# The seventh value unit of the memory between output units, the eighth behind the queries, small products spread

### What is the reference?

```
xn = rmsnorm(x);  z = xn @ w_in                 # q, k, v of 12 heads, u of the state space model
mixed = [rmsnorm(dilated_attention(q, k, v)), rmsnorm(ssm(u))]
h = x + mixed @ w_out                           # units "O"
kv = rmsnorm(mem) @ w_xkv                       # keys: units "MK", values: units "MV"
q = rmsnorm(rmsnorm(h) @ w_xq)                  # units "XQ"
h = h + softmax(q k^T / 16) v @ w_xo            # units "XO"
y = h + conv_ffn(rmsnorm(h))                    # units "UP", "DN"
```

### What does the change do?

The panel order becomes: two output panels, the last value panel, two output panels, the query panels. Value unit 6 runs after the fourth output unit, value unit 7 takes the place that 6 had, and the place of 7 stays empty. The products of the sample group, so far two lumps of 16 calls, go four at a time behind the last four matmul calls of another unit. The pieces of value unit 5 are put between the products of the short attention.

```diff
@@ -126,16 +126,21 @@
 
     def square(kind, name):
         out = []
-        for j in range(4):
+        for j in range(2 if kind == "O" else 4):
             p = panel(name, j)
             out += [(kind, 2 * j + ct, ct, None, (p,)) for ct in range(2)]
         return out
 
     for j in range(X - 1):
         units += memory_values(j)
-    units += square("O", "w_out")
+    outputs = square("O", "w_out")
+    last = memory_values(X - 1)
+    units += outputs + last[:1]
+    for j in range(2, 4):
+        p = panel("w_out", j)
+        units += [("O", 2 * j + ct, ct, None, (p,)) for ct in range(2)]
     units += square("XQ", "w_xq")
-    units += memory_values(X - 1)
+    units += last[1:]
     units += square("XO", "w_xo")
     for f in range(NF):
         p = panel("w_up", f)
@@ -987,6 +992,8 @@
             for k in range(KT):
                 taken(act, unit_of(kind, k))
                 nc.scalar.activation(sqh[:, k], hT[:, k], ACT.Square).then_inc(n_sq, 1)
+                if kind == "O" and k == 3:
+                    memory_values(6)
 
         squares("O")
 
@@ -1006,7 +1013,7 @@
             if j:
                 query_root(j - 1)
         query_root(X - 1)
-        memory_values(6)
+        memory_values(7)
         for h in range(X):
             act.wait_ge(xs_m, h + 1)
             nc.scalar.activation(Px[:, h], bank[HEAD_BANK[h]][:, 0:NMEM], ACT.Exp,
@@ -1014,7 +1021,6 @@
         act.wait_ge(xm_m, 1)
         nc.scalar.activation(Pxm[:], Pxm[:], ACT.Exp, scale=XE ** -0.5, bias=xst[:, 1, X:X + 1],
                              accum_out=xst[:, 2, X:X + 1]).then_inc(xm_e, 1)
-        memory_values(7)
         for b in range(2):
             act.wait_ge(xs_t, b + 1)
             nc.scalar.activation(PTx[:, 2 * b:2 * b + 2], bank[CROSS_BANK[b]].rearrange("p (h m n) -> p h m n", h=2, m=2),
@@ -1839,17 +1845,17 @@
             pe.wait_ge(tz_c, 2)
             column_sums(bank[7][:, 0:NMEM], XMsq[:, 0:1], x_st)
 
-        def sample_additions(j):
+        def sample_additions(ghs):
 
             pe.wait_ge(us_ld, 16 * 2 * DT)
             pe.wait_ge(tz_c, 2)
-            wt = (WBR, WBI)[j]
-            for gh in range(GH):
-                for l in range(2):
-                    ins = nc.tensor.matmul(bank[6][64 * l:64 * l + 64, 16 + GH * j + gh:17 + GH * j + gh],
-                                           wt[64:P, gh, 64 * l:64 * l + 64], UTs[64:P, 2 * gh + l:2 * gh + l + 1],
-                                           start=True, stop=True)
-            if j:
+            for gh in ghs:
+                for j, wt in enumerate((WBR, WBI)):
+                    for l in range(2):
+                        ins = nc.tensor.matmul(bank[6][64 * l:64 * l + 64, 16 + GH * j + gh:17 + GH * j + gh],
+                                               wt[64:P, gh, 64 * l:64 * l + 64], UTs[64:P, 2 * gh + l:2 * gh + l + 1],
+                                               start=True, stop=True)
+            if ghs[-1] == GH - 1:
                 ins.then_inc(ls_p, 1)
 
         def state_outputs(a, half):
@@ -1871,7 +1877,7 @@
             if half:
                 ins.then_inc(y_p, 1)
 
-        steps = {MEM_AT: (memory_rows,), unit_of("V", 14): (sample_additions, 0), unit_of("VX", 2): (sample_additions, 1)}
+        steps = {MEM_AT: (memory_rows,)}
         assert not set(steps) & {at - n for at in Y_AT for n in range(2)}
         for y in range(2):
             for at, step in ((WB_AT, input_weights), (MZ_AT, impulses), (UT_AT, chunks), (L_AT, additions)):
@@ -1901,6 +1907,11 @@
                 main(i, range(4))
                 sum_pieces(i - 1)
                 main(i, range(4, KT))
+            elif i == unit_of("V", 14):
+                main(i, range(4))
+                for k in range(4, KT):
+                    main(i, range(k, k + 1))
+                    sample_additions(range(2 * k - 8, 2 * k - 6))
             else:
                 main(i)
             if (kind, g, ct) == ("K", 2, 0):
@@ -2069,9 +2080,10 @@
             for x, (g, at, n, _) in enumerate(MT[4 * b:4 * b + 4]):
                 ins = nc.tensor.transpose(bank[TM_BANK[b]][0:n, P * x:P * x + P], Sn[:, at:at + n], ident)
             ins.then_inc(m_tr, 1)
-        MV(5, range(2))
+        MV(5, range(1))
         pe.wait_ge(m_tc, 4)
         for g in range(G):
+            MV(5, range(g + 1, g + 2))
             tiles = [(k, n, vals) for k, (g_, _, n, vals) in enumerate(MT) if g_ == g]
             for y, (k, n, vals) in enumerate(tiles):
                 for h in range(H):
@@ -2086,12 +2098,12 @@
             for t in range(4 * b, min(6, 4 * b + 4)):
                 ins = nc.tensor.transpose(bank[(6, 4)[b]][:, P * (t % 4):P * (t % 4) + P], flat_a[:, P * t:P * t + P], ident)
             ins.then_inc(a_xp, 1)
-        MV(5, range(2, 5))
+        MV(5, range(4, 6))
         pe.wait_ge(m_ot, 1)
         for g in range(G):
             ins = nc.tensor.transpose(bank[5][:, P * g:P * g + P], Ot[:, g].rearrange("p l e -> p (l e)"), ident)
         ins.then_inc(m_t, 1)
-        MV(5, range(5, KT))
+        MV(5, range(6, KT))
         pe.wait_ge(m_sq, 1)
         nc.tensor.matmul(bank[3][:, 0:MIN], ones[:], sqm[:], start=True, stop=True).then_inc(m_st, 1)
 
@@ -2111,6 +2123,8 @@
 
             for k in range(KT):
                 main(unit_of(kind, k), range(6) if kind == "O" and k < MM else range(KT))
+                if kind == "O" and k == 3:
+                    MV(6)
 
         project("O")
 
@@ -2128,9 +2142,9 @@
             main(unit_of("XQ", 2 * j + 1))
             if j:
                 query_sums(j - 1)
-        MV(6, range(2))
+        MV(7, range(2))
         query_sums(X - 1)
-        MV(6, range(2, KT))
+        MV(7, range(2, KT))
 
 
         for h in range(X):
@@ -2146,7 +2160,6 @@
                     ins = nc.tensor.matmul(bank[5][32 * h:32 * h + 32, NMEM * y:NMEM * y + NMEM], QXM[:, 2 * h + e],
                                            keys[:, 2 * h + e], start=e == 0, stop=e == 1)
         ins.then_inc(xm_s, 1)
-        MV(7)
 
         for b in range(2):
             pe.wait_ge(xs_n, 2 * b + 2)
```

### What did one profiled run look like?

One profiled execution on the slowest core, in us unless ns is written; L12 is line 12 of the kernel. 1 busy time (PEld: TensorE's weight loads), 2 busy tenths in 40 slices (PEclk: granted clock), 3 DMA queues, 4 the chain that ended last, 5 costly groups with the idle time before them and its releaser, 6 DMA issues.

```text
span 462.5 us, 9154 instructions; the slowest of 8 cores (453.1 to 462.5 us)
## 1 busy us (share of the span) xinstructions
PE 452.6 (98%) x3590; PEld 398.6 (86%) x3590; DVE 278.8 (60%) x893; ACT 157.6 (34%) x387; POOL 53.9 (12%) x122
## 2 busy tenths in 40 slices
PE   7699999999999999999999999999999999999997
PEld 7588888887677678888788889988999999999997
DVE  0356497999878994853956334372367777774000
ACT  1235844313411252438273441244134333332000
POOL 0000039743030009200000000000000000000000
PEclk9889999999999999999999999999999999999999
DMA  7798000020243057959723339998488888855870
GB/s 177 210 302 301 4 0 2 0 92 1 92 164 131 3 183 81 202 133 318 294 92 103 140 94 314 329 336 331 151 290 291 278 282 283 284 190 161 278 279 26
DMA packets 18314, 83.52 MB, mean 181 GB/s; under 512 B 3052, under 2 KB 6236, under 8 KB 11072
## 3 DMA queue, kind: packets, MB, share of 16 engines
q1 hardware_dynamic: 16592, 81.04, 53.6%
q0 software_dynamic: 1536, 1.78, 2.6%
q10 hardware_dynamic: 144, 0.12, 0.1%
HBM read 80.61 MB, written 1.72 MB: 178 GB/s over the span
## 4 chain that ended last, share of the span: by engine, by line
PE 82%; DMA 9%; ACT 3%; DVE 2%; SPq 1%; issue 1%; DVEq 0%; ACTq 0%
PE pair L1740 65%; DMA W<-in_w_xq 5%; DMA W<-in_w_in 4%; PE pair L1696 3%; PE pair L1787 2%; ACT Sm L893 1%; DMA mask<-in_mask 1%; PE pair L1685 1%; PE pair L2167 1%; PE pair L1831 1%; PE pair L2139 1%; PE pair L2020 1%; PE pair L1979 1%; PE pair L1752 1%; PE pair L1869 0%
## 5 line engine op out<-in xcount | busy, mean ns | idle before, releaser
L1740 PE MATMUL pair<-W,XW 128*128 128x256 f32 x432 | 100.0, 386 | 3.2 <-DMA W<-in_w_in 3.2
L1740 PE MATMUL pair<-XW,W 128*128 128x258 f32 (+4 forms) x448 | 97.2, 369 | 1.7 <-DVE XW L1077 1.7
L1740 PE MATMUL pair<-XB,W 128*128 128x134 f32 x832 | 96.5, 277 | 0.6 <-DMA W<-in_w_xq 0.6
L1740 PEld LDWEIGHTS pair<-XB,W 128*128 128x128 f32 x832 | 95.8, 189 | 0.8 <-DMA W<-in_w_xq 0.8
L1740 PEld LDWEIGHTS pair<-W,XW 128*128 128x128 f32 x432 | 82.0, 193 | 16.5 <-DMA W<-in_w_in 3.6
L1740 PEld LDWEIGHTS pair<-XW,W 128*128 128x128 f32 x448 | 76.7, 189 | 17.3 <-issue 2.5
L1740 PE MATMUL pair<-A,W 128*128 128x134 f32 x352 | 40.5, 277 | 0.0
L1740 PEld LDWEIGHTS pair<-A,W 128*128 128x128 f32 x352 | 40.4, 189 | 0.0
L1054 ACT ACTIVATE cv<-UB,cols 128x134 f32<-128x134 f32 x44 | 21.8, 498 | 52.1 <-DVE UB L1620 43.1
L1134 DVE RECIPROCAL rs<-rs 128x258 f32<-128x258 f32 (+3 forms) x20 | 32.4, 1619 | 11.3 <-ACT rs L730 11.3
L1740 PE MATMUL pair<-XA,W 128*128 128x134 f32 x256 | 29.8, 277 | 0.0
(11 more groups left out here) (367 smaller groups left out, 578.8 us busy)
## 6 DMA issues: line engine op xcount, KB each, us to landing
W<-in_w_up SPq DMA_DIRECT2D x22, 1024.0 KB, 5.6
W<-in_w_down SPq DMA_DIRECT2D x16, 704.0 KB, 5.7
W<-in_w_in SPq DMA_DIRECT2D x9, 1024.0 KB, 4.9
W<-in_w_xkv SPq DMA_DIRECT2D x8, 1024.0 KB, 14.7
W<-in_w_out SPq DMA_DIRECT2D x4, 1024.0 KB, 5.1
W<-in_w_xq SPq DMA_DIRECT2D x4, 1024.0 KB, 12.6
W<-in_w_xo SPq DMA_DIRECT2D x4, 1024.0 KB, 21.7
stage<-in_xc SPq DMA_DIRECT2D x3, 1032.0 KB, 16.8
```

Of the source, the lines that this page charges most:

```text
L1740: ins = nc.tensor.matmul(out, *pairs[k], start=k == (6 if early else 0), stop=k == (5 if early else len(pairs) - 1))
```

### How long did it take before?

| | us |
|---|---|
| median of 3 runs | 465.78 |
| lowest and highest | 463.55, 465.80 |
| the profiled execution | 464.29 |
| its span, slowest core (core 6) | 462.5 |
| spans of the eight cores | 453.1 to 462.5 |
| TensorE busy in the span | 452.6 (98%) |
| TensorE weight loads | 398.6 (86%) |
| VectorE, ScalarE, GpSimd busy | 278.8, 157.6, 53.9 |

### What was predicted before the run?

TensorE, 98% busy, was taken as the bound. +3.65 - 0.5 (softmax) - 0.5 (small products) = about +2.6, with up to 1 us for the residual input: +3.0, 468.8 us; predicted 468.6, range 465.5 to 471.5.

### Did it help?

Run time went up by 2.0%.

The changed kernel takes 474.18 us (median of 5 runs), the kernel before, measured together with it, 465.01 us: ratio 1.0197, 95% interval 1.0165 to 1.0230, about 9.2 us slower. In some executions the four cores of one half of the chip, or one core, run clearly longer at a lower granted clock, and these are left out of every ratio (of the changed kernel one of the five, 498.49 us). The slowest core of the profiled execution (474.1 us) is now core 1 with a span of 472.3 us; the others take 460.5 to 468.6 us.

What follows compares the result with a forecast made beforehand.

Steps and rivals of the forecast that it cites:

- +3.15 for the emptied place: Eighth value unit gone from the cross attention's softmax: +3.65 us put in before the query units, only about 0.5 back.
- The value unit between the output units: Before the query units: 3.65 us of value work put in front of them costs about that much.
- The softmax: Cross attention: transposes still wait for VectorE, first pair about 2.6 us, second some 0.5 more; about 0.5 of 3.65 returns.
- The small products: Two lumps of 1.02 and 1.03 us: spread between wide matmuls, their weight loads hide partly, saving perhaps 0.5 us.
- The queue: Weight panels: fourth output panel waits for the second output unit, about 277.0 us, with the query panels behind it.
- the forecast's 303 to 304 us: Landing of the last query panel: the same 27.6 us of DMA work, begun about 4.9 us later less some pipelining.
- the old wait stays: Query units: panel lands at 303 to 304 us, TensorE ready at about 302.5; the existing wait for it remains.
- The residual input behind an output panel: Residual input, now issued behind an output panel: costs up to 1 us.
- Ready at the edge: Query units: TensorE was ready just before the last query panel landed at 299.77 us, so they run on the transfers' edge.

### Why was the prediction wrong?

Forecast were 468.6 us, 3 us slower, within 465.5 to 471.5. Measured were 474.18 us, 9.2 us slower. The sign was right, and of the reasons given the main one, value work taken from a place where it covered VectorE; the size was off by a factor of three, and the time lies outside the range. The main cause of the 9.2 us is idle time of TensorE that the new order opens, with a low clock behind it. It opens in three places: in front of the probabilities of the cross attention, at the last query panel and at the residual input. To this the spreading of the small products adds work and waits.

Undone one after the other, the parts are as follows. With the residual input issued early again the kernel was 7.8 us slower than the one before; with the spreading undone as well 5.6; with the last query panel also issued ahead of the caches 3.4. So the residual input carries some 1.4 us, the spreading 2.2, the late panel 2.2, and the emptied place in front of the probabilities 3.4. The intervals of neighbouring steps overlap, so the first three sizes are only as good as the stages that bear them out, and they hold for this order of undoing: in the changed kernel itself three cores waited 0.37 to 1.28 us for the last query panel, and the slowest, held up before by the residual input, did not wait for it at all. The forecast had +3.15 for the emptied place, nothing for the panel, -0.5 for the spreading and up to 1 for the residual input. The steps that failed are the spreading, in its sign, and the late panel, at nothing; the low clock behind waits was in none of its terms.

- The value unit between the output units was put at +3.65 us, since TensorE was busy there. That held: from the first output unit to the first query unit the cores took 14.8 us before, and 18.2 with the residual input issued early and the small products in lumps.
- The softmax was forecast to keep TensorE waiting about 2.6 us, with only 0.5 us of the 3.65 coming back. The wait was 2.64 us in all eight cores. Where the clock stayed up, the way from the scores to the first unit of the next projection (w_xo) took 15.9 us against 16.3, so 0.4 came back: this step was right. The step that was missing is the clock: in six of eight cores TensorE's granted clock fell from 1.0 to 0.5 behind that wait, and the work up to that unit took 1.2 to 1.6 us longer still. Ten unused matmul calls in the gap kept the clock up in all eight. The Trainium skill, "TensorE: Matmul & The Clock Gate", section "What's actually happening", describes such a gate, half rate or full rate by how busy the array has lately been; the trace agrees, with 0.50 as its lower level.
- The small products were forecast to save 0.5 us, as weight loads would be hidden between wide matmuls. This step failed in its sign. Each group of sixteen small instructions behind one wide call cost 0.2 us more than the same work in lumps, 0.8 us in all; the pieces of the fifth value unit cost 1.3 us, of which some 0.65 us are longer waits of TensorE for ScalarE. Alone, the spreading made the kernel 3.9 us slower. Why a group costs more than a lump no run tells.
- The queue was read rightly in part: the fourth output panel waits for the second output unit, and the query panels wait behind it. Missed was that the last query panel then goes into the slot of the second output panel and waits for the fourth output unit, 7.6 us after the start of the first one; in the changed kernel it was issued 8.4 to 12.4 us after that start, against 4.4 to 5.1 before. The landing came out near the forecast all the same (29.7 to 30.9 us after that start; the forecast's 303 to 304 us is 30.4 to 31.4). As the way to it left out the slot, that is luck in part.
- The step "the old wait stays" failed. Landing at 303 to 304 us with TensorE ready at 302.5 leaves a wait of 0.5 to 1.5 us by the forecast's own figures, and its sum has nothing for it. With the spreading undone and the residual input early the wait for the last query panel was 1.1 to 2.95 us on five cores (0.4 to 0.7 before), and the longest one cost 6 us with the low clock behind it. With the panel also issued ahead of the caches, no core waited for it. The Trainium skill, "DMA: Bandwidth & Descriptors", section "Queues, rings and completion order", says that each DMA engine takes its descriptors in ring order. The trace agrees: behind the caches the panel landed after 29.6 to 32.1 us and the first cache after 21.5 to 25.2; ahead of them the panel after 20.9 to 25.2 and the cache after 23.8 to 27.9.
- The residual input behind an output panel was given up to 1 us. On the slowest core it was a wait of 2.72 us and then an output and a value unit at half clock, 24.2 us from the first output unit to the first query unit, where six cores took 18.6 to 18.9. It did not add up to 5.6 us in the kernel's time, though: with the residual input issued early again, the kernel still took 1.0168 times the time of the one before, and other cores waited up to 2.29 us for the last query panel.
- "Ready at the edge" was counted as a mean. The time is that of the slowest of eight cores, which differ by 8 us and more before this stage; a wait that hits one or two of the late ones sets the end.

Left open: why the spreading costs 3.9 us in the time when made alone and 2.1 in its two stages, and why the clock falls behind the same wait on some cores and not on others.

### What carries over to other kernels?

A piece of filler work is worth what its old place loses: before moving it, see which chain of another engine it covers, and count the idle time that opens plus the clock behind it. Small products cut into groups between large ones can cost more than in a lump: here 0.2 us a group, with nothing saved. When a unit moves, follow every panel behind it through the ring: whose slot does it get now, and when is that slot free? Everything behind a delayed issue is late as well, here the residual input and the query panels. And where a forecast has a landing and a time of readiness, put their difference into the sum.

### What did the runs show of the hardware?

- Idle stretches of 2.64 us brought TensorE's granted clock down to 0.50 in some cores and not in others of the same execution (six of eight in the changed kernel, two kept 7.7 us). With the gap filled but for 0.21 and 0.27 us, none of eight fell.
- Idle time was not needed for a fall: in the kernel before, one core had a clock of 0.50 for 3 us behind the two lumps of small products (64 by 64, one column), with TensorE busy throughout, and took 21.9 us for a stage that took 20.4 elsewhere. Waits of 1.91 and 2.44 us for the residual input, on one core each, brought no fall.
- Behind the longest wait the clock stayed at 0.50 for about 6 us of full work, though TensorE was busy from its end on: a wait of 2.95 us cost 6.0.
- Eight small products (64 by 64, one column) behind a wide call took 0.2 us more than both take in streams of their own (1.18 against 0.51 + 0.46 us). The Trainium skill, "TensorE: Matmul & The Clock Gate", section "The mechanism", says that a weight load is pulled ahead of matmuls in flight when it targets a row group that does not conflict, or the background weight buffer; whether that is the reason here no run tells.
